# Row tiles scaled by VectorE and turned by DMA in a hybrid attention block on eight cores

**Profiler page.** How to read it: one execution, slowest core, us unless ns; L and a number is a source line. 1 busy time by engine, 2 the same in 40 slices (tenths; PEclk the granted TensorE clock), 3 DMA queues, 4 the chain that set the end, 5 groups by cost and what they waited for, 6 DMA issues and landing times.

```text
span 1282.5 us, 28353 instructions; the slowest of 8 cores (1270.4 to 1282.5 us)
## 1 busy us (share of the span) xinstructions
PE 1185.1 (92%) x8070; PEld 625.0 (49%) x8070; DVE 690.3 (54%) x1823; ACT 524.6 (41%) x950; POOL 237.9 (19%) x561
## 2 busy tenths in 40 slices
PE   1889999987999998999989999998999989999997
PEld 1445555444555555555657544544544434444443
DVE  1626414566777756686776656765643333334334
ACT  3567321055676455667757103535411111121121
POOL 0001000031313322222143004645400100000000
PEclk9999999999999999999999999999999989999999
DMA  9936678413142410504051536142152996434432
GB/s 185 234 116 201 104 117 141 84 29 72 25 88 39 81 39 16 101 15 81 19 89 28 98 63 102 39 83 31 30 104 41 173 152 252 173 138 156 159 112 99
DMA packets 124305, 125.25 MB, mean 98 GB/s; under 512 B 91904, under 2 KB 113408, under 8 KB 114688
## 3 DMA queue, kind: packets, MB, share of 16 engines
q1 hardware_dynamic: 112880, 86.51, 26.1%
q0 software_dynamic: 11280, 36.93, 18.0%
HBM read 124.55 MB, written 16.91 MB: 110 GB/s over the span
## 4 chain that ended last, share of the span: by engine, by line
PE 73%; DMA 10%; DVE 8%; issue 4%; ACT 3%; SPq 1%; DVEq 1%; ACTq 0%; POOL 0%; POOLq 0%
PE bk L1012 24%; PE pvt L1159 17%; PE sc L1012 14%; PE pvt L1092 6%; PE sc L1067 6%; DMA U<-kr 4%; DMA KV<-kr 3%; DMA R<-w_big 2%; PE pvt L1037 1%; ACT QYA L1218 1%; DVE U L1456 1%; PE pvt L1137 1%; DMA KV<-kept 1%; DVE px L1573 1%; DVE QYA L1476 1%
## 5 line engine op out<-in xcount | busy, mean ns | idle before, releaser
L1012 PE MATMUL bk<-R,HT 128*128 128x512 bf16 (+1 forms) x1952 | 510.0, 369 | 4.9 <-issue 1.8
L1287 ACT ACTIVATE px<-sc 128x512 bf16<-128x512 f32 (+4 forms) x432 | 220.7, 515 | 127.0 <-PE sc L1067 107.8
L1012 PEld LDWEIGHTS bk<-R,HT 128*128 128x128 bf16 x1952 | 182.3, 98 | 147.0 <-issue 26.8
L1012 PE MATMUL sc<-R,HT 128*128 128x512 bf16 x864 | 196.7, 384 | 4.6 <-DVE tb L1388 4.6
L1067 PE MATMUL sc<-QYA,KV 128*128 128x512 bf16 (+3 forms) x544 | 179.3, 330 | 3.8 <-ACT px L1287 2.5
L1092 PE MATMUL pvt<-KV,px 128*128 128x129 bf16 x1302 | 141.8, 222 | 16.6 <-DVE px L1573 10.7
L1092 PEld LDWEIGHTS pvt<-KV,px 128*128 128x128 bf16 x1302 | 101.4, 98 | 98.1 <-issue 38.8
L1012 PEld LDWEIGHTS sc<-R,HT 128*128 128x128 bf16 x864 | 84.5, 99 | 104.8 <-issue 10.7
L1159 PE MATMUL pvt<-HT,QYA 128*128 128x512 bf16 x384 | 90.7, 379 | 0.0
L1369 DVE TENSOR_TENSOR kr<-ta,tb 128x512 bf16<-128x512 f32 (+2 forms) x128 | 72.0, 573 | 28.1 <-DVE tb L1359 17.4
L1287 ACT ACTIVATE U<-sc 128x512 bf16<-128x512 f32 (+4 forms) x144 | 64.6, 450 | 32.4 <-PE sc L1067 27.6
(11 more groups left out here) (163 smaller groups left out, 1450.1 us busy)
## 6 DMA issues: line engine op xcount, KB each, us to landing
KV<-x SPq DMA_DIRECT2D x19, 1024.0 KB, 5.8
R<-w_big POOLq DMA_DIRECT2D x18, 1024.0 KB, 12.7
R<-x SPq DMA_DIRECT2D x8, 1024.0 KB, 5.7
out<-KV SPq DMA_DIRECT2D x8, 1024.0 KB, 3.9
out<-R SPq DMA_DIRECT2D x7, 1024.0 KB, 3.9
rt<-ropeA SPq DMA_DIRECT2D x64, 96.0 KB, 3.2
HT<-w_out POOLq DMA_DIRECT2D x6, 1024.0 KB, 14.7
QYA<-x SPq DMA_DIRECT2D x5, 1024.0 KB, 6.6
```

What stands on the lines that cost most here:

```text
L1012: i = e.matmul(p.BK[b.bank][:, 0:b.w], lhsT=p.HT[:, kc, b.tt * 128:(b.tt + 1) * 128], rhs=w_[:, kc, :], start=(kc == 0), stop=(kc == 15))
L1287: e.activation(out=p.PX[s.f % NPX][0:rows, s.lo:s.hi], in_=p.BK[s.f % 2][0:rows, s.lo:s.hi], func=ACTF.Exp, scale=1.0 / math.sqrt(128.0)). ...
```

**Starting point.**

| what | before |
|---|---|
| time of the profiled execution | 1283.54 us |
| its span (slowest core, core 0) | 1282.5 us |
| spans of the eight cores | 1270.4 to 1282.5 us |
| mean granted TensorE clock of the cores | 0.985 to 0.989 |
| PE busy over the span | 1185.1 us (92%) |
| DVE, ACT, POOL busy over the span | 690.3, 524.6, 237.9 us |
| PE busy in 0 to 15 us, 15 to 30 us | 0.00, 3.28 us |
| PE busy in 75 to 90 us, 90 to 105 us | 12.60, 14.01 us |
| PE waiting for scaled rows (L1218), 59 to 165 us | 4.8 us, 4 times, 2.4 us at most |
| DMA busy share in 45 to 60 us, 75 to 90 us, 120 to 135 us | 1.00, 0.38, 0.91 |
| row tile (1 MB) from issue to landing | 4.8 us least, 6.9 us median, 21.0 us most |
| DVE product of 128x2048 float32 by a column and a matrix (L1599, at the end) | 2352 ns |

**Reference program.**

```python
D_MODEL = 2048; BATCH = 8; SEQ = 2048

def _rmsnorm(x, g):
    xf = x.astype(jnp.float32)
    y = xf * lax.rsqrt(jnp.mean(xf * xf, axis=-1, keepdims=True) + RMS_EPS)
    return (y * g.astype(jnp.float32)).astype(x.dtype)

def reference(x, w_in, ..., w_out, norm_g, final_g):
    h = _rmsnorm(x, norm_g[l])
    proj = h @ w_in[l]
    (qa, kca, vca, ksa, vsa, kwa, vwa, za, ga, qb, kb, vb, zb) = jnp.split(proj, offsets, axis=-1)
    qa = _rope(qa)
    kc = _compress(_rope(kca), cmp_k_pos[l], cmp_k_w1[l], cmp_k_w2[l])
    vc = _compress(vca, cmp_v_pos[l], cmp_v_w1[l], cmp_v_w2[l])
    o_cmp, p_cmp = _compressed_attention(qa, kc, vc)
    o_sel = _selected_attention(qa, _rope(ksa), vsa, _select_blocks(p_cmp, S))
    o_win = _banded_attention(qa, _rope(kwa), vwa, WIN_A)
    y_a = (gates[0] * o_cmp + gates[1] * o_sel + gates[2] * o_win) * jax.nn.silu(za)
    y_b = _banded_attention(_rope(qb), _rope(kb), vb, WIN_B, sink=sinks) * jax.nn.silu(zb)
    x = x + jnp.concatenate([y_a, y_b], axis=-1) @ w_out[l]
    return _rmsnorm(x, final_g)
```

**Modification.** Rows of tiles t = 6 to 15 are no longer scaled by ScalarE and turned by TensorE. VectorE multiplies the tile by its row factor and by the gain, which is loaded once as a matrix of 128 equal rows (G), and a DMA on the queue of SyncE turns the 128x2048 result straight into HT. For tiles 0 to 5 GpSimd scales the last 512 of the 2048 columns and ScalarE the rest. The first weight slab is asked for once row tile 0 has landed; the second slab is asked for one place earlier in the list. The items of tiles 6 and on stand at other places, and the third slab (QA0) is loaded in two halves, the second (whose space holds G) after the last tile is scaled. The wait of the mask loads moves from ScalarE's to VectorE's scaling.

```diff
--- before.py
+++ after.py
@@ -476,40 +476,31 @@
         o.add("xm", t)
         o.add("prep", t)
     for t in range(FIRST):
+        if t + 2 == W1_AFTER:
+            o.add("load", "w1")
         if t + 2 < FIRST:
             o.add("xs", t + 2)
             o.add("xm", t + 2)
         o.dense(KC_KS_KW, t)
         if t + 2 < FIRST:
             o.add("prep", t + 2)
-            if t + 2 == W1_AFTER:
-                o.add("load", "w1")
+    after = {0: (("xs", 6), ("xm", 6)), 1: (("xs", 7), ("xm", 7)), 2: (("xs", 8),), 3: (("xm", 8),), 4: (("xs", 9),)}
     for t in range(FIRST):
         o.dense(VC_VS_VW, t)
-        if t == 2:
-            o.add("xs", FIRST)
-            o.add("xm", FIRST)
-        if t == 3:
-            o.add("prep", FIRST)
-            o.add("xs", FIRST + 1)
-            o.add("xs", FIRST + 2)
-            o.add("xm", FIRST + 1)
-        if t == 5:
-            o.add("prep", FIRST + 1)
-            o.add("xs", FIRST + 3)
-            o.add("xm", FIRST + 2)
+        for item in after.get(t, ()):
+            o.add(*item)
     tv = FIRST
     for t in range(FIRST, NT):
         o.dense(KC_KS_KW, t)
-        if t + 2 < NT:
-            o.add("prep", t + 2)
         if t + 4 < NT:
             o.add("xs", t + 4)
+        if t + 3 < NT:
+            o.add("xm", t + 3)
         if t + 4 == NT - 1:
             o.add("load", "w2")
             o.add("load", "ga")
-        if t + 3 < NT:
-            o.add("xm", t + 3)
+        if t + 3 == NT - 1:
+            o.add("load", "w2b")
         if t % 2:
             o.dense(VC_VS_VW, tv)
             tv += 1
@@ -562,6 +553,27 @@
 BY_J = {b.j: b for b in BLOCKS if b.bid != GATES}
 
 
+TD = 6
+PC = 1536
+
+
+def wait_scaled(e, p, t):
+
+    if t < TD:
+        e.wait_ge(p.act_hb, t + 1)
+        e.wait_ge(p.pool_hb, t + 1)
+    else:
+        e.wait_ge(p.dve_hb, t - TD + 1)
+
+
+def wait_rows_turned(e, p, t):
+
+    if t < TD:
+        e.wait_ge(p.dve_ht, 2 * t + 2)
+    else:
+        e.wait_ge(p.d_ht[t % 2], 16 * ((t - TD) // 2 + 1))
+
+
 def wait_turned(e, p, b):
 
     for j in range(max(0, b.j - N_EARLY - 1), b.j - N_EARLY + 1):
@@ -607,6 +619,7 @@
     p.pos_d = din("pos_t", [2, 128, 32])
     p.sinks_d = din("sinks_bc", [128, 16])
     p.gcol_d = din("g_col", [128, 16])
+    p.g_d = din("g_row", [D])
     p.fg_d = din("fg_bc", [128, 16, 128])
     p.ropeA_d = din("ropeA", [NT, 128, 192])
     p.ropeB_d = din("ropeB", [NT, 128, 96])
@@ -630,6 +643,7 @@
     p.QYA = sb("QYA", [128, 8, S], BF16)
     lo = flat(p.QYA[:, 0:4, :])
     p.HB = [lo[:, 0:2048], lo[:, 2048:4096]]
+    p.G = flat(p.QYA[:, 6:8, :]).bitcast(F32)
     p.QAW = flat(p.QYA[:, 4:8, :]).rearrange("p (k c) -> p k c", k=16)
 
     KV = [sb(f"KV{k}", [128, 8224], BF16) for k in range(2)]
@@ -718,6 +732,8 @@
     p.d_nb, p.d_mk = sem("d_nb"), [sem(f"d_mk{i}") for i in range(4)]
     p.d_w = {R0: sem("d_wr0"), R1: sem("d_wr1"), QAW: sem("d_wqa")}
     p.d_most = [sem("d_most0"), sem("d_most1")]
+    p.d_ht, p.d_g = [sem("d_ht0"), sem("d_ht1")], sem("d_g")
+    p.dve_hb, p.pool_hb = sem("dve_hb"), sem("pool_hb")
     p.d_kt = [sem("d_kt0"), sem("d_kt1")]
     p.d_ga, p.d_w2 = sem("d_ga"), sem("d_w2")
     p.d_wo = [sem(f"d_wo{i}") for i in range(3)]
@@ -792,8 +808,13 @@
     for it in ORDER.items:
         if it[0] == "xm":
             t = it[1] + 3
+            wait_scaled(e, p, t - 3)
+            if t - 3 >= TD:
+                e.dma_start(out=p.HT[:, :, (t - 3) * 128:(t - 2) * 128], in_=p.HB[(t - 3) % 2], transpose=True
+                            ).then_inc(p.d_ht[(t - 3) % 2], 16)
+            if t == 7:
+                e.dma_start(out=p.G, in_=bc_first(p.g_d, 128)).then_inc(p.d_g, 16)
             if t < NT:
-                e.wait_ge(p.act_hb, t - 2)
                 if t == 3:
                     e.wait_ge(p.d_w[R0], 32)
                 if t == 4:
@@ -823,7 +844,7 @@
             u = it[1]
             e.wait_ge(p.d_nb, 16 * (u.sel + 1))
             if u.sel == 0:
-                e.wait_ge(p.act_hb, NT)
+                e.wait_ge(p.dve_hb, NT - TD)
             elif u.sel == 2:
                 e.wait_ge(p.pe_pv, K1_STEP)
             else:
@@ -870,7 +891,7 @@
 
 def pool_program(p):
     e = p.nc.gpsimd
-    LOADS = {"w0": KC_KS_KW, "w1": VC_VS_VW, "w2": QA0, "w3": K1_V1, "w4": QA1, "w_za0": ZA0, "w_qb0": QB0,
+    LOADS = {"w0": KC_KS_KW, "w1": VC_VS_VW, "w2": QA0, "w2b": QA0, "w3": K1_V1, "w4": QA1, "w_za0": ZA0, "w_qb0": QB0,
              "w_qb1": QB1, "w_za1": ZA1, "w_zb0": ZB0, "w_zb1": ZB1}
 
     def thirds(dst, src, sem, most):
@@ -913,22 +934,34 @@
                 e.wait_ge(p.pe_hid, 4 if nm == "w3" else 2)
             elif nm == "w2":
                 e.wait_ge(p.d_x[(NT - 1) % 3], 16 * ((NT - 1) // 3 + 1))
+            elif nm == "w2b":
+                e.wait_ge(p.dve_hb, NT - TD)
             elif nm == "w0":
-                pass
+                e.wait_ge(p.d_x[0], 16)
             elif nm == "w1":
 
                 e.wait_ge(p.d_x[W1_AFTER % 3], 16 * (W1_AFTER // 3 + 1))
             else:
                 before = {ZA0: QA1, QB0: ZA0, QB1: KB_VB, ZA1: QB0, ZB0: QB1, ZB1: ZA1}[bid]
                 e.wait_ge(p.pe_pm, blk_of(before, NT - 1).n + 1)
-            if bid in EARLY:
+            if nm in ("w2", "w2b"):
+                q = slice(0, 8) if nm == "w2" else slice(8, 16)
+                e.dma_start(out=space(bid)[:, q, :], in_=p.wb_d[bid][:, q, :]).then_inc(p.d_w[QAW], 16)
+            elif bid in EARLY:
                 thirds(space(bid), p.wb_d[bid], p.d_w[SPACE[bid]], p.d_most[EARLY.index(bid)])
             else:
                 slab(space(bid), p.wb_d[bid], p.d_w[SPACE[bid]])
 
     m = 0
     for it in ORDER.items:
-        if it[0] == "load":
+        if it[0] == "xm" and it[1] < TD:
+            t = it[1]
+            e.wait_ge(p.dve_rstd, t + 1)
+            if t >= 2:
+                e.wait_ge(p.pe_tr, 2 * t - 2)
+            e.tensor_scalar(out=p.HB[t % 2][:, PC:D], in0=p.XIN[t % 3][:, PC:D], scalar1=p.RSTD[:, t:t + 1], scalar2=None,
+                            op0=ALU.mult).then_inc(p.pool_hb, 1)
+        elif it[0] == "load":
             load(it[1])
             if it[1] == "ga":
 
@@ -986,6 +1019,8 @@
     def prep(t):
         e.wait_ge(p.act_hb, t + 1)
         for half in range(2):
+            if half:
+                e.wait_ge(p.pool_hb, t + 1)
             if t >= 1:
                 e.wait_ge(p.dve_ht, 2 * t - 1 + half)
             for kc in range(half * 8, half * 8 + 8):
@@ -1000,7 +1035,7 @@
                 e.wait_ge(landed, count)
                 if b.bid in EARLY:
                     e.wait_ge(p.d_most[EARLY.index(b.bid)], 16)
-            e.wait_ge(p.dve_ht, 2 * b.tt + 2)
+            wait_rows_turned(e, p, b.tt)
             if b.prev is not None:
                 e.wait_ge(p.dve_pm, b.prev.rd)
                 e.wait_ge(p.act_pm, b.prev.ra)
@@ -1028,7 +1063,7 @@
         e.wait_ge(p.d_w[(R0, R1)[v]], 64)
         e.wait_ge(p.act_kt, blk_of(VC_VS_VW, NT - 1).j + 1)
         e.wait_ge(p.pool_pos, 4)
-        e.wait_ge(p.dve_ht, 32)
+        e.wait_ge(p.dve_ht, 2 * TD)
         w1 = (p.R0, p.R1)[v][:].rearrange("p (l j) -> p l j", l=32)
         for jc in range(2):
             out = p.BK[3 + 2 * v + jc][:, 0:258].rearrange("p (h c) -> p h c", h=2)
@@ -1215,7 +1250,7 @@
         e.wait_ge(p.dve_rstd, t + 1)
         if t >= 2:
             e.wait_ge(p.pe_tr, 2 * t - 2)
-        e.mul(out=p.HB[t % 2], in_=p.XIN[t % 3], mul=p.RSTD[:, t:t + 1]).then_inc(p.act_hb, 1)
+        e.mul(out=p.HB[t % 2][:, 0:PC], in_=p.XIN[t % 3][:, 0:PC], mul=p.RSTD[:, t:t + 1]).then_inc(p.act_hb, 1)
 
     def post(b):
         pm = p.BK[b.bank]
@@ -1249,7 +1284,7 @@
         kind = it[0]
         if kind == "xs":
             squares(it[1])
-        elif kind == "xm":
+        elif kind == "xm" and it[1] < TD:
             normalise(it[1])
         elif kind == "post":
             post(it[1])
@@ -1531,6 +1566,17 @@
             t = it[1]
             e.wait_ge(p.act_ss, t + 1)
             e.reciprocal(out=p.RSTD[:, t:t + 1], in_=p.SS[:, t:t + 1]).then_inc(p.dve_rstd, 1)
+        elif kind == "xm" and it[1] >= TD:
+            t = it[1]
+            e.wait_ge(p.dve_rstd, t + 1)
+            if t == TD:
+                e.wait_ge(p.d_g, 16)
+            if t - 2 < TD:
+                e.wait_ge(p.pe_tr, 2 * t - 2)
+            else:
+                wait_rows_turned(e, p, t - 2)
+            e.scalar_tensor_tensor(out=p.HB[t % 2], in0=p.XIN[t % 3], scalar=p.RSTD[:, t:t + 1], in1=p.G,
+                                   op0=ALU.mult, op1=ALU.mult).then_inc(p.dve_hb, 1)
         elif kind == "prep":
             t = it[1]
             for half in range(2):
@@ -1632,6 +1678,7 @@
         "pos_t": np.ascontiguousarray(np.stack([np.asarray(cmp_k_pos[0], np.float32).T,
                                                 np.asarray(cmp_v_pos[0], np.float32).T])),
```

(1 more changed line is left out.)

**Estimate beforehand.** Up to 150 us the kernel was taken as one chain on TensorE, matmuls and turns of scaled rows. Terms: 11 + 4.8 + 3 - 6 = 12.8 us, taken as 12, giving 1274 us; range 1266 to 1283.

**After the run.** The kernel needs nearly the same time, 0.46% more.

The changed kernel takes 1290.36 us (median of 13 runs) against 1285.34 us for the kernel before in the same sessions. The ratio is 1.0046, 95% interval 1.0025 to 1.0067: slower by 0.46%, about 6 us, where 12 us less were forecast. Medians are over all runs, ratios over the undisturbed ones.

What follows compares the result with a forecast made beforehand.

Steps and rivals of the forecast that it cites:

- The sign: Whole kernel: 12 us less, 1274 us; chance of faster 0.84, within 0.2% 0.07, slower 0.09.
- the term of what comes back: Turns by DMA: waits of 1 to 2 us each, 6 us in all with the gain rows on a full DMA.
- the four odd tiles: Tiles 9, 11, 13 and 15: 6.5 us left for a turn landing in 6 to 10 us.
- the gains that were counted: Up to 150 us: 11 us of turns off TensorE, 4.8 us of idling for scaled rows, 3 us at the start.
- The rival: Turns plus row loads exceed the DMA, ten tiles each wait over 2.5 us, end at 1290 us; slower had chance 0.09.
- The room per tile: In the rival: two blocks of TensorE leave 7.3 us of DMA per tile for turns and row loads.
- TensorE's own part: Tiles 6 to 15: 160 of 256 turning matmuls leave TensorE, 11 us; idling for ScalarE's rows goes, 4.8 us.
- The start: First block, at 30.2 us before: rows first, both ready when weights land at 26 to 28 us; 3 us in all.
- The range: Whole kernel: 1266 to 1283 us around a forecast of 1274 us.

**Why the prediction was wrong.**

- **The sign.** Forecast were 12 us faster, with a range that ended 2.9 us below the kernel before. Measured: slower by 0.46% (1290.4 against 1285.3 us). The main cause is that weight loads, two halves of the third slab of 1 MB each and three small loads between them, were released just when the last row tiles were being turned (transposed) by DMA. These turns then took up to 24.8 us, and TensorE waited. With only these loads held back until the last turn had landed, the kernel took 1273.8 us, 0.9944 of the kernel before, and the last turns landed within 5.0 us on every core. The collision thus costs 1.0% (1.0046 against 0.9944), about 13 us.

- **Which of the loads.** It takes several of them. With the second half alone held back, the turn of the last tile landed within 6.2 us on every core, but an earlier turn still took 20.2 us on one core and the ratio was 1.0023. With the second half and the small loads held back the ratio was 0.9945, with both halves held back and the small loads early 0.9953: both as good as all held back. Why the first half and the small loads harm most together stays open.

- **The step that failed is the term of what comes back.** It counted 6 us: turns of 6 to 10 us, a little late for the four odd tiles. It looked for the competition in the row loads and the gain rows, and left the third slab out, though the diff itself shows the new release of its second half on the scaling of the last tile. On the slowest core the turns of tiles 13 and 15 took 10.9 and 24.1 us. The last also started late, because the slow turn of tile 13 kept the buffer. TensorE waited 21.8 us for turned rows there, and the three blocks behind the longest waits took 7.0 us more than 3.62 us each, a cost for which the forecast had no term: 28.8 us in all. From the outside it comes to much the same: the gains that were counted are 18.8 us, so a measured loss of 6 us means that nearly 25 us came back instead of 6.

- **The rival was named with the wrong mechanism.** The prediction's way to a slower kernel was that turns and row loads together exceed the DMA, every tile waiting. Its time, 1290 us, is what was measured. That its time fits is luck. With the weight loads held back, the same ten turns and the same row loads left TensorE waiting 0.7 to 4.4 us in all, by core, and not over 2.5 us for each of ten tiles, and from 125 us on it was busy 39.8 of 40 us on the slowest core, against 20.6 in the changed kernel. The room per tile was misread too: three blocks run per two tiles, so TensorE leaves 5.5 us per tile and not 7.3. What was wrong was that transfers needed tens of microseconds later ran beside one that TensorE was waiting for.

- **An undisturbed turn is cheaper than forecast, a disturbed one far dearer.** The forecast multiplied a 512-wide turn by four: 4.8 us of issue, 6 to 10 us to land. With the weight loads held back a 2048-wide turn on the slowest core held the queue for 1.6 us at least and landed in 4.3 us at least, 4.5 at the median, 7.3 at most. In the changed kernel it took up to 24.8 us.

- **TensorE's own part held, in the main.** The ten tiles' turns left TensorE (160 matmuls fewer), and it was full from 60 to 95 us. In the kernel before with only the start of the change the compression, the stage behind all tiles, began at 177.9 us in the mean of the cores; with all of the change and the weight loads held back, at 171.2. So the turns by DMA are worth 6.7 us there once they are undisturbed, where the forecast had 9.8 us (11 and 4.8 less 6). Of what comes back, the 6 us were then about right on the slowest core: tiles 9 and 11 waited 1.2 and 2.3 us for their turned rows, and the block after the second took 6.5 us instead of 3.6, 6.4 us in all. That it fits is in part luck, as the turns were cheaper than forecast. Where the missing 3 us went no run shows. In the changed kernel the trace shows what stood ahead of tile 11: VectorE's list asks for the row factor of tile 12 first, and the rows of tile 12 were issued behind the turn of tile 9 on SyncE's queue, at 98.8 us, and took 8.0 us to land. Another order of these items wasn't tried.

- **The start was right.** With the first weights asked for behind the first rows and GpSimd scaling a quarter of tiles 0 to 5, and nothing else changed but the place of the second slab, the kernel took 0.9981 of the time before (0.9966 to 0.9997), 2.4 us less, where 3 us were forecast. The first block began at 25.4 to 28.2 us instead of 29.1 to 31.0, and what it waited for changed from the second rows to the weights.

- **The range was wrong for a reason the profile offered.** A 512-wide turn had already been seen landing after 16.8 us, nearly seven times its median, in the kernel before. It was quoted, and then not used: the sum went by the median for an operation that had moved onto TensorE's path. On a kernel whose time is the slowest of eight cores, the tail sets the time: six cores started the compression 2 us early to 8 us late, and the two that were 16 to 21 us late made the result.

**What to carry to other kernels.**

Where a DMA becomes a step that TensorE waits for, list every other transfer that may be in flight then, and what releases it. A load that is needed tens of microseconds later should wait for the last critical transfer to land, not for the event that starts it; here two waits turned a loss of 0.46% into a gain of 0.56%, and TensorE did not wait for the delayed slab, whose first block ran 25 us after it was asked for. When the time is that of the slowest of many cores, price such a step by its worst landing, not by its median.

**What the runs showed of the hardware.**

- A DMA turn can take five times as long beside weight loads. The same 512 KB turn landed in 4.2 to 5.0 us on all cores from 110 us on with no weight load beside it. Over the same time it took up to 12.1 us in the kernel with only one load of 1 MB beside the turns, up to 5.7 us in the one with only the three small loads, and up to 24.8 us with both halves and the small loads. On the slowest core the DMA engines were then busy all the time and moved 118 GB/s in 125 to 165 us, where those of the kernel before moved 116 GB/s at a busy share of 0.70. Parts 2 and 3 of the profile's page show the packets in the changed kernel, by size and by queue:

```profile
DMA packets 145248, 131.53 MB, mean 102 GB/s; under 512 B 112720, under 2 KB 134224, under 8 KB 135504
q1 hardware_dynamic: 133824, 92.80, 29.5%
q0 software_dynamic: 11280, 36.93, 17.2%
```

- The queue of SyncE, which carries the turns, has 133,824 packets, and most packets of the kernel are under 512 B; the weights' queue has 11,280 of 3.3 KB on average (36.93 MB over 11,280). The kernel before had 91,904 packets under 512 B, so ten turns added some 20,800: an estimate of 2,080 packets of 250 B for each turn. The Trainium skill's page "DMA: Bandwidth & Descriptors", section "Queues, rings and completion order", says that each DMA engine takes a whole packet from each queue with work in turn. If its packets are those that the profile counts, a turn waits behind a large packet once per small one, and the slow turns beside the weight loads are in keeping with that. No run here shows the order of single packets. That rule would slow all cores alike, while the slowest turns of the changed kernel were between 10.4 and 24.8 us, and what makes that spread stays open.

- A wait of TensorE costs more than its length. In the changed kernel, slowest core, the block after 0.31 us of waiting took 3.61 us. After two waits of 1.89 and 2.06 us with 0.4 us of work between them it took 6.40 us, after 6.61 us of waiting also 6.40 us, and in the stretch of that wait and a second one of 12.79 us the granted clock was 0.73. A full clock is 2.4 GHz, and the lower level is 1.2. A block of 16 matmuls that takes 6.40 us instead of 3.61 therefore ran mostly at the lower level.

- GpSimd scales 128x512 float32 to bf16 in 1.56 us, and ScalarE 128x1536 in 1.58 us, so the quarter was the even split: three times the columns in the same time.
